# Two-layer mixture-of-experts trunk: the general path placed first, the sort of the tokens in two parts, branches with a hint

## The diff under test

On each engine the branch is taken as soon as the flag is known, which is now worked out right behind the counts; the general path's code lies ahead of the short path's, and behind the short path's the common code follows. A hint instruction some way ahead of the branch tells the engine of it. The sort is done in two halves of 256 slots: in the short path the second half follows the first expert's gate and up product, and the turning of the combine weights follows the second expert's. The two factors of the tokens are stored with the 128 features of a chunk next to each other, and were read with a stride of 8 before. The one-hots are written half by half, and the weights are computed behind the second half of them.

```diff
 hn_rounded = same_memory("hn_rounded", arena_at + 4 * EX["made"][0], TC * D).rearrange(
-    "p (t d) -> p t d", t=TC)
-hn_rest = same_memory("hn_rest", arena_at + 4 * (EX["made"][0] + TC * D), TC * D).rearrange("p (t d) -> p t d", t=TC)
+    "p (t c q) -> p t c q", t=TC, c=DC)
+hn_rest = same_memory("hn_rest", arena_at + 4 * (EX["made"][0] + TC * D), TC * D).rearrange("p (t c q) -> p t c q", t=TC, c=DC)
...
-    gap_exp=1, member_ready=1, rank_done=1, hn_turned=4, hn_kept=4, hn_rest_ready=4, onehot_ready=TC, offs_ready=1,
-    sorted_done=DC, sorted_kept=DC, weighted_ready=TC, spread_turned=1, spread_kept=1, tail_zero=1,
+    gap_exp=1, member_ready=1, rank_done=1, hn_turned=4, hn_kept=4, hn_rest_ready=4, onehot_ready=2 * TC, offs_ready=1,
+    sorted_done=DC, sorted_kept=DC, flag_ready=1, weighted_ready=TC, spread_turned=1, spread_kept=1, tail_zero=1,
...
+        hint = pe.mark_branch_hint_location()
         pe.wait_ge(const_rest_in, 16)
         pe.wait_ge(*s.member_ready.at(1))
...
-        pe.wait_ge(*s.hn_rest_ready.at(4))
-        pe.wait_ge(*s.onehot_ready.at(TC))
-        for c in range(DC):
-            if c >= 4:
-                pe.wait_ge(*s.sorted_kept.at(c - 3))
-            for part in (hn_rounded, hn_rest):
+        def sort(half):
+            slots = slice(half * T, (half + 1) * T)
+            pe.wait_ge(*s.hn_rest_ready.at(4))
+            pe.wait_ge(*s.onehot_ready.at(TC * (half + 1)))
+            if half == 1:
+                pe.wait_ge(*s.sorted_kept.at(4))
+            for c in range(DC):
+                for part in (hn_rounded, hn_rest):
+                    for t in range(TC):
+                        last = mm(ps[:, 4 + c // 2, (c % 2) * T:(c % 2 + 1) * T], part[:, t, c, :],
+                                  sorter[:, t, slots], start=part is hn_rounded and t == 0,
+                                  stop=part is hn_rest and t == TC - 1)
+                if c % 2:
+                    last.then_inc(s.sorted_done.sem, 1)
+        def turn_spread():
+            pe.wait_ge(*s.weighted_ready.at(TC))
+            pe.wait_ge(*s.sorted_kept.at(8))
+            for j in range(4):
                 for t in range(TC):
-                    last = mm(ps[:, c % 4, :], part[:, t, c:D:DC], sorter[:, t, :],
-                              start=part is hn_rounded and t == 0, stop=part is hn_rest and t == TC - 1)
-            last.then_inc(s.sorted_done.sem, 1)
-        pe.wait_ge(*s.weighted_ready.at(TC))
-        for j in range(4):
-            for t in range(TC):
-                last = turn(ps[:, 6 + j // 2, (j % 2) * T + t * P:(j % 2) * T + (t + 1) * P],
-                            weighted[:, t, j * P:(j + 1) * P])
-        last.then_inc(s.spread_turned.sem, 1)
+                    last = turn(ps[:, 6 + j // 2, (j % 2) * T + t * P:(j % 2) * T + (t + 1) * P],
+                                weighted[:, t, j * P:(j + 1) * P])
+            last.then_inc(s.spread_turned.sem, 1)
...
-        pe.wait_ge(*s.sorted_kept.at(DC))
-        pe.wait_ge(*s.offs_ready.at(1))
+        pe.wait_ge(*s.flag_ready.at(1))
         big = pe.value_load(flag[0:1, l:l + 1], min_val=0, max_val=1)
-        with pe.If(big == 0):
-            for e in range(NE):
...
-        with pe.Else():
+        pe.br_cond(big == 0, f"pe_short_{l}", f"pe_general_{l}").branch_hint(hint)
+        with nc.body(f"pe_general_{l}", valid_engines=[mybir.EngineType.PE]):
+            sort(0)
+            sort(1)
+            turn_spread()
+            pe.wait_ge(*s.offs_ready.at(1))
             for e in range(NE):
...
+            pe.br(f"pe_joined_{l}")
+        with nc.body(f"pe_short_{l}", valid_engines=[mybir.EngineType.PE]):
+            sort(0)
+            for e in range(NE):
+                pe.wait_ge(gate_up_in[l][slot_of(e)], 32 * (e // NEXP + 1))
+                pe.wait_ge(*s.xe_ready.at(e + 1))
+                gate_up(slot_of(e), e % 2).then_inc(s.gate_up_used.sem, 1)
+                if e >= 2:
+                    pe.wait_ge(*s.y_kept.at(e - 1))
+                    if e >= 3:
+                        pe.wait_ge(*s.y_stored.at(e - 2))
+                    turn_y().then_inc(s.y_turned.sem, 1)
+                    pe.wait_ge(down_in[l][slot_of(e - 1)], 16 * ((e - 1) // NEXP + 1))
+                    pe.wait_ge(*s.hid_ready.at(e))
+                    down(slot_of(e - 1)).then_inc(s.expert_used.sem, 1)
+                if e == 1:
+                    turn_spread()
+                pe.wait_ge(*s.gate_up_kept.at(e + 1))
+                turn_gate_up().then_inc(s.gate_up_turned.sem, 1)
+                if e == 0:
+                    sort(1)
+                    pe.wait_ge(down_in[l][slot_of(0)], 16)
+                    pe.wait_ge(*s.hid_ready.at(1))
+                    down(slot_of(0)).then_inc(s.expert_used.sem, 1)
...
+            pe.br(f"pe_joined_{l}")
+        nc.switch_bb(f"pe_joined_{l}")
         pe.wait_ge(*s.spread_kept.at(1))
...
         for g in range(4):
             act.wait_ge(*s.hn_turned.at(g + 1))
-            part = slice((g % 2) * 512, (g % 2 + 1) * 512)
-            nc.scalar.copy(hn_rounded[:, g // 2, part], ps[:, g, :]).then_inc(s.hn_kept.sem, 1)
+            part = slice((g % 2) * 64, (g % 2 + 1) * 64)
+            nc.scalar.copy(hn_rounded[:, g // 2, :, part],
+                           ps[:, g, :].rearrange("p (q c) -> p c q", c=DC)).then_inc(s.hn_kept.sem, 1)
+        hint = act.mark_branch_hint_location()
         act.wait_ge(*s.group_shifted.at(1))
         activate(g_exp, g_shift, ACT.Exp).then_inc(s.group_exp.sem, 1)
         act.wait_ge(*s.gap_ready.at(1))
...
         act.preload_act_table(ACT.Silu)
-        for c in range(DC):
-            act.wait_ge(*s.sorted_done.at(c + 1))
-            nc.scalar.copy(sorted_x[:, c, 0:PAIRS], ps[:, c % 4, :]).then_inc(s.sorted_kept.sem, 1)
-        act.wait_ge(*s.offs_ready.at(1))
-        act.wait_ge(*s.weighted_ready.at(TC))
+        act.wait_ge(*s.flag_ready.at(1))
         big = act.value_load(flag[0:1, l:l + 1], min_val=0, max_val=1)
...
+        def keep_sorted(half):
+            for p in range(4):
+                act.wait_ge(*s.sorted_done.at(4 * half + p + 1))
+                nc.scalar.copy(sorted_x[:, 2 * p:2 * p + 2, half * T:(half + 1) * T],
+                               ps[:, 4 + p, :].rearrange("p (n t) -> p n t", t=T)).then_inc(s.sorted_kept.sem, 1)
+        act.br_cond(big == 0, f"act_short_{l}", f"act_general_{l}").branch_hint(hint)
+        with nc.body(f"act_general_{l}", valid_engines=[mybir.EngineType.Activation]):
+            keep_sorted(0)
+            keep_sorted(1)
+            act.wait_ge(*s.offs_ready.at(1))
...
+            act.br(f"act_joined_{l}")
+        with nc.body(f"act_short_{l}", valid_engines=[mybir.EngineType.Activation]):
+            keep_sorted(0)
+            act.wait_ge(*s.offs_ready.at(1))
...
+                step_silu(e)
+                if e == 0:
+                    keep_sorted(1)
...
-        for g in range(4):
-            dve.wait_ge(*s.hn_kept.at(g + 1))
-            part = slice((g % 2) * 512, (g % 2 + 1) * 512)
-            tt(hn_rest[:, g // 2, part], ps[:, g, :], hn_rounded[:, g // 2, part],
-               ALU.subtract).then_inc(s.hn_rest_ready.sem, 1)
+        def rests(two):
+            for g in two:
+                dve.wait_ge(*s.hn_kept.at(g + 1))
+                part = slice((g % 2) * 64, (g % 2 + 1) * 64)
+                tt(hn_rest[:, g // 2, :, part], ps[:, g, :].rearrange("p (q c) -> p c q", c=DC),
+                   hn_rounded[:, g // 2, :, part], ALU.subtract).then_inc(s.hn_rest_ready.sem, 1)
+        hint = dve.mark_branch_hint_location()
+        rests((0, 1))
         dve.wait_ge(*s.rank_done.at(1))
         counts = ps[:, 5, 2 * NE:3 * NE]
         do(v.tensor_copy(count_sb, counts))
+        mark(red(best[0:1, 0:1], count_sb[0:1, :], AX.X, ALU.max))
         do(v.tensor_tensor_scan(start, ones[:, 0:NE], count_sb, 0.0, ALU.mult, ALU.add))
+        ts(flag[0:1, l:l + 1], best[0:1, 0:1], float(BLK), None, ALU.is_gt).then_inc(s.flag_ready.sem, 1)
+        rests((2, 3))
         do(tt(start, start, count_sb, ALU.subtract))
         do(tt(place, ps[:, 5, 0:2 * NE].rearrange("p (t e) -> p t e", t=TC),
               start.unsqueeze(1).to_broadcast([P, TC, NE]), ALU.add))
...
         mark(red(slot_a, hot_a, AX.X, ALU.add))
         mark(red(slot_b, hot_b, AX.X, ALU.add))
         sync()
-        for t in range(TC):
-            do(ts(onehot[:, t, :], iota, slot_a[:, t:t + 1], None, ALU.is_equal))
-            stt(out=sorter[:, t, :], in0=iota, scalar=slot_b[:, t:t + 1], in1=onehot[:, t, :],
-                op0=ALU.is_equal, op1=ALU.add).then_inc(s.onehot_ready.sem, 1)
+        def onehots(half):
+            part = slice(half * T, (half + 1) * T)
+            for t in range(TC):
+                mark(ts(onehot[:, t, part], iota[:, part], slot_a[:, t:t + 1], None, ALU.is_equal))
+            sync()
+            for t in range(TC):
```

(138 more changed lines are left out.)

## The computation

```python
D_MODEL, SEQ, DEPTH = 1024, 256, 2
N_GROUPS, EXPERTS_PER_GROUP, N_EXPERTS, TOP_K_INNER, D_EXPERT = 4, 8, 32, 2, 256

def hierarchical_moe(h, w_group, b_group, w_router, b_router, w_gate, w_up, w_down):
    t = h.reshape(B * L, D)                       # 256 tokens x 1024, all float32
    g_sel = jnp.argmax(t @ w_group + b_group, axis=-1)          # one of 4 groups
    e_in = ...                                    # the logits of the 8 experts of that group
    top_v, top_i = lax.top_k(e_in, TOP_K_INNER)   # two experts for each token
    combine = ...                                 # (tokens, 32): weights of the chosen experts, else 0
    y = jnp.zeros_like(t)
    for e in range(N_EXPERTS):
        hid = jax.nn.silu(t @ w_gate[e]) * (t @ w_up[e])
        y = y + combine[:, e:e + 1] * (hid @ w_down[e])
    return y.reshape(B, L, D)

# in each layer: x = x + gate2 * hierarchical_moe(h2, ...)
```

## The kernel as it stood

| what | value |
|---|---|
| time, median of 3 (range) | 1026.45 us (1025.32 to 1027.62) |
| time of the profiled execution, its span | 1026.23 us, 1024.4 us |
| TensorE, matmul | 920.6 us busy (90%) |
| TensorE, weight load | 638.0 us busy (62%) |
| VectorE | 494.1 us busy (48%) |
| ScalarE | 223.1 us busy (22%) |
| read from HBM | 303.84 MB, 298 GB/s over the span |
| chain that ended last | TensorE 63%, queue of SyncE 12%, VectorE 10%, transfers 9%, ScalarE 3%, issue 3% |

### One profiled run, no edit

One profiled execution on the slowest core, in us unless ns is written; L12 is line 12 of the kernel. 1 busy time (PEld: TensorE's weight loads), 2 busy tenths in 40 slices (PEclk: granted clock), 3 DMA queues, 4 the chain that ended last, 5 costly groups with the idle time before them and its releaser, 6 DMA issues.

```text
span 1024.4 us, 14670 instructions
## 1 busy us (share of the span) xinstructions
PE 920.6 (90%) x6008; PEld 638.0 (62%) x6008; DVE 494.1 (48%) x1073; ACT 223.1 (22%) x427; POOL 9.7 (1%) x20
## 2 busy tenths in 40 slices
PE   4799999998899999888689999999979999988886
PEld 3658888877755554444384787887866555544446
DVE  2678799798631111111048779989173111111113
ACT  2002331301412222112131223221032222211123
POOL 1000100000000000000000001000000000000000
PEclk9699999999799999999879998999989999999998
DMA  9999622679679999999954944343854999999951
GB/s 275 387 386 386 206 83 83 241 262 411 277 296 414 416 414 415 416 417 415 393 209 152 340 175 138 106 164 129 337 232 179 415 417 417 414 417 416 415 236 43
DMA packets 85832, 305.92 MB, mean 299 GB/s; under 512 B 4240, under 2 KB 6912, under 8 KB 69376
## 3 DMA queue, kind: packets, MB, share of 16 engines
q1 hardware_dynamic: 85344, 304.44, 76.0%
q0 software_dynamic: 416, 0.46, 0.6%
HBM read 303.84 MB, written 1.05 MB: 298 GB/s over the span
## 4 chain that ended last, share of the span: by engine, by line
PE 63%; SPq 12%; DVE 10%; DMA 9%; ACT 3%; issue 3%; DVEq 0%; ACTq 0%
PE ps L536 17%; PE ps L777 15%; PE ps L792 7%; DMA space<-in_w_up 7%; PE ps L530 5%; PE ps L480 5%; SPq L449 4%; DVE space L1162 4%; SPq L451 4%; SPq L455 3%; PE ps L691 3%; PE ps L717 2%; DMA space<-in_w_ada 2%; PE ps L762 2%; PE ps L471 2%
## 5 line engine op out<-in xcount | busy, mean ns | idle before, releaser
L777 PE MATMUL ps<-space,hT 128*64 128x256 f32 x2048 | 236.8, 384 | 28.5 <-DMA space<-in_w_up 26.0
L777 PEld LDWEIGHTS ps<-space,hT 128*64 128x64 f32 x2048 | 143.1, 137 | 105.6 <-DMA space<-in_w_up 31.7
L536 PE MATMUL ps<-hT,space 128*128 128x256 f32 x768 | 170.5, 383 | 0.0
L536 PEld LDWEIGHTS ps<-hT,space 128*128 128x128 f32 x768 | 146.5, 192 | 23.3 <-issue 3.3
L480 PEld LDWEIGHTS ps<-const,space 128*128 128x128 f32 (+1 forms) x564 | 67.0, 152 | 110.8 <-issue 99.7
L480 PE MATMUL ps<-const,space 128*128 128x128 f32 (+1 forms) x564 | 100.8, 306 | 31.6 <-issue 15.3
L1513 DVE COPY space<-ps 128x256 f32<-128x256 f32 x64 | 27.2, 425 | 209.7 <-PE ps L777 209.7
L792 PE MATMUL ps<-space,rstd 128*64 128x512 f32 x512 | 123.9, 604 | 0.0
L1048 ACT COPY space<-ps 128x512 f32 x64 | 37.8, 590 | 299.4 <-PE ps L480 299.4
L1162 DVE SCALAR_TENSOR_TENSOR space<-space,silu_c 128x512 f32<-128x512 f32 x132 | 99.2, 752 | 4.7
L1306 DVE SCALAR_TENSOR_TENSOR space<-space,taps 128x256 f32<-128x256 f32 x232 | 92.3, 476 | 0.0
(11 more groups left out here) (176 smaller groups left out, 752.9 us busy)
## 6 DMA issues: line engine op xcount, KB each, us to landing
space<-in_w_gate SPq DMA_DIRECT2D x64, 1024.0 KB, 19.5
space<-in_w_up SPq DMA_DIRECT2D x64, 1024.0 KB, 21.5
space<-in_w_down SPq DMA_DIRECT2D x64, 1024.0 KB, 19.1
space<-in_w_ada SPq DMA_DIRECT2D x24, 2048.0 KB, 15.0
space<-in_w_in SPq DMA_DIRECT2D x14, 2048.0 KB, 18.3
space<-in_w_out SPq DMA_DIRECT2D x4, 2048.0 KB, 8.2
space<-in_w_attn_out SPq DMA_DIRECT2D x2, 2048.0 KB, 8.3
space<-in_w_conv_out SPq DMA_DIRECT2D x2, 2048.0 KB, 8.7
```

Of the source, the lines that this page charges most:

```text
L536: last = mm(ps[:, bank + n // 2, (n % 2) * T:(n % 2 + 1) * T], wt[:, c, n * P:(n + 1) * P], hT[:, c, :], start=c == 0, stop=c == DC - 1)
L777: last = mm(ps[g * BLK:(g + 1) * BLK, 0, 0:FE], xe[:, buffer, c, :], gate_up_of(slot)[:, g, c, :], start=c == 0, stop=c == DC - 1)
```

## A guess before measuring

The prediction took weight transfers to bound the expert loop after the first few experts. With zero for the entry, 1026.45 - 11.5 for the waits behind the loops + 1 for the jump into the short path gave about 1016 us, range 1010 to 1027.

## On the chip

The kernel now needs 1.2% less time.

The changed kernel takes 1013.58 us (median of 4, 1012.12 to 1016.71) against 1026.81 us, a ratio of 0.9877 with a 95% interval of 0.9849 to 0.9904: faster by 13.2 us. The profiled execution took 1014.54 us, its span is 1012.7 us. Sums of busy time hardly moved, as the first table of its page shows.

A forecast was written before the change was run, and what follows sets the result against it.

The forecast's parts named there:

- the exits: Behind the expert loops, TensorE's 12.8 us of waits should shrink to a few tenths each: about 11.5 us less.
- the earlier start of the first expert: At the loop entry, the first expert's product should start about 5 us earlier; counted as zero in the total.
- the first down refill: At the entry, second sort half (some 4.8 us) and weights precede the first down product, whose end frees the next slot.
- The third expert: In the expert loop, it should begin within 2 us of its old time.
- the jump into the short path: At the entry, flag known some 3 us before the first one-hots; 1 us added in all.
- The feared outcome of about 1030 us: Rival: every jump costs its refetch, wait behind the loop stays, entry adds 2 us a layer; chance of slower 0.10.
- its entry half: The rival's part at the entry: the jump into the short path adds another 2 us a layer.
- The contiguous factors: In the sort, TensorE streams the same columns; the contiguous factors may give a few tenths.

## Afterwards

### Why the prediction was right

**The main cause is TensorE's jump out of the expert loop.** The medians fell by 13.2 us, and the traces put 13.8 us behind the two loops; all else nearly cancels. TensorE used to stand idle there for 6.27 and 2.62 us in layer 0 and for 3.87 us in layer 1; after the change it waits 0.27 and 0.28 us. With the short path of TensorE alone put back ahead of the general path, waits of 6.22 and 3.33 us returned and the kernel took 1022.38 us. With a jump over only 12 products the wait stayed at 0.27 us, and the kernel took 1014.62 us. It is thus not the jump as such but a jump to code far ahead. That the wait is one for instructions, which the forecast only read from the order of the code, the transfers show: each of the three old waits holds one 16 KB transfer on the instruction queue, which lands 1.5 to 1.6 us before TensorE goes on, and after the change none runs around the loops' ends. The Trainium skill says this in "Runtime: NRT & Kernel Launch", section "Instruction fetch mechanics": code is fetched ahead in sequence, and a taken branch to a target outside the current window of pages has to wait for a fetch. The far and the near jump of this case agree with it: 6.27 us, with such a transfer, and 0.27 us, without one.

**The size of that term was nearly right.** Forecast were 11.5 us for the exits, from 12.8 us of waits that should shrink to tenths. The waits shrank by 12.2 us, and 1.6 us more came from the work behind them. The first 38 products behind the loop of layer 0 ran at a granted clock of 0.50 after the 7.5 us of idle time before, and at 0.78 in the mean after 1.5 us; that was not in the sum.

**Zero for the earlier start of the first expert: nearly right as a sum, not as a reason to split.** The first expert's product starts 4.2 and 6.5 us earlier, where about 5 us were forecast. Yet the loops end 1.1 us later in layer 0 and 1.7 us earlier in layer 1. The forecast looked at the first down refill; that one came 2.2 and 5.0 us earlier, and the loops did not follow it. The second one came 2.2 us later and 0.7 us earlier, as the second half of the sort and the turning of the combine weights now stand ahead of the second down product; and in 15 of the 16 loops of the eight profiles taken in this case the loop ended 205.7 to 206.9 us after that second refill was issued. The third expert, which should have begun within 2 us of its old time, began 2.2 us later in layer 0 and 0.7 us earlier in layer 1. The forecast missed that the interleaving can lose: with both halves of the sort ahead of the first expert, and everything else as changed, the kernel took 1008.14 us, and its loops ended at 244.7 and 244.1 us behind the logits, against 247.6 and 244.9 us. The loss goes with the granted clock. In layer 0 of the changed kernel the first half of the sort and the first expert's product took 5.57 and 5.36 us at 0.69 and 0.68; with TensorE's short path alone put back ahead of the general path, and the sort still in halves, they took 4.08 and 3.67 us at 1.00, and the loops ended at 244.8 and 244.7 us. So the near zero of the sum is in part luck: in a second profile of the changed kernel the loops ended 0.6 and 0.5 us later than before.

**One microsecond for the jump into the short path: right for the wait, and it hangs on the early branch.** TensorE waited 0.89 us in layer 0 and 0.14 us in layer 1 behind the last one-hots, where the kernel before had 0.14 us in layer 0. Without the hint the changed kernel's waits were 3.23 and 0.58 us. Whether the jump also has a part in the lower clock of layer 0's sort is not shown: in the second profile of the changed kernel the clock was low in layer 1 too, behind a wait of 0.14 us. With the general path put first but the branch left behind the sort and without a hint, the loops ended 5.8 and 8.2 us later than before, and the kernel took 1026.26 us: the order alone only moves the wait from the loop's end to its start. The feared outcome of about 1030 us, with the waits behind the loops staying and another 2 us at each entry, did not come about; but its entry half is real, and larger than the 2 us a layer that it was given, wherever nothing hides the jump.

The contiguous factors were counted as a few tenths. With the sort kept in one piece, its 64 products of half the columns took 9.39 us and the 32 of before 9.58 us, both in layer 0 and at a mean granted clock of 0.82; this fits a few tenths but does not isolate the factors, as the products were cut differently too.

Summed up, -10.5 us was forecast, and the two profiled spans differ by -11.7 us: the exits brought 2.3 us more than forecast, the entry and the loops 1.6 us more, and stretches that the change does not touch took 2.7 us back. The medians differ by another 1.5 us, which two single executions do not show.

### What to carry to other kernels

When an engine's idle time is put down to nothing and stands right behind a block of branches, look at what the taken path jumps over and whether the instruction queue moves a transfer in that time, and let the path that really runs lie next to the code that follows it. In this kernel the jump did not vanish but moved to the other end of the block; so take the branch as early as its flag can be known, ahead of work that the engine has to wait for anyway. Before starting a first tile earlier, find the event that paces the transfers (here the second slot given back) and see whether that one moves.

### What the runs showed of the hardware

The same far jump cost TensorE 6.2 to 6.3 us in layer 0, while the transfers moved 386 GB/s, and 3.3 to 3.9 us in layer 1, where next to nothing else moved (0.01 of the transfer engines' time from 999.56 to 1003.42 us before). By the trace the 16 KB on the instruction queue took 1.05 us in layer 0 and 0.88 us in layer 1 in both kernels with this jump (before, and with TensorE's order put back). What differs lies ahead of the transfer: it started 3.6 us after the wait began in layer 0, and 1.4 and 0.9 us after it in layer 1. From its landing to TensorE's next product it was 1.5 to 1.6 us in all four. The profile does not name the engine that a transfer of this queue serves; that it is TensorE is read from the times.

A second wait of 2.62 us followed after 14 turns once, in layer 0 of the kernel before; a second 16 KB landed 1.5 us before its end. When TensorE's order alone was put back, the second 16 KB came just as long after the first (5.9 us from start to start, 6.0 before), but TensorE found 32 turns to run without a break and did not wait. So what seems to count is how much of the new code the first 16 KB held; two profiles do not show more.

The granted clock at the entry differs between layers of one execution. The windows view of the kernel after, first expert of layer 0 and of layer 1:

```profile
280.80:286.30 5.50, 5.36 (x32) 3.66 (x32) 4.47 (x15) 0.00 (x0) 0.00 (x0) 0.69 0.00 0
```

```profile
763.20:767.00 3.80, 3.67 (x32) 2.65 (x32) 3.34 (x13) 0.00 (x0) 0.00 (x0) 1.00 0.00 0
```

The same 32 products took 5.36 us at a mean of 0.69 and 3.67 us at 1.00. In the second profile of the changed kernel it was the other way round (3.67 us in layer 0, 5.33 us in layer 1). The difference is 1.7 us for this product alone.
